# Hybrid decoder layer on 8 cores: which blocks are projected ahead of the attention, a stretch of attention without other work on four score banks, and where weights are converted

## The chip, the cores and the metric

One Trainium2 chip, all 8 of its cores. Each core runs the same program on its own half of one of four sequences, and no core talks to another. The metric is the device time of the slowest core in microseconds (us). Engines are named as the profile names them: PE (TensorE), PEld (its weight loads), DVE (VectorE), ACT (ScalarE), POOL (GpSimd), SP (SyncE, here used for DMA issue alone).

## The reference

```python
a = rms_norm(x, mix_norm_g)
u, q, k, v = split(a @ w_in)                       # 4 x 512 columns of 1024
y_pool = multiscale_pool_mixer(u, pool_w, pool_scale)   # windows 2/4/8/16
y_attn = dilated_attention_mixer(q, k, v, ...)     # 8 heads of 64, patterns
                                                   # (128,1), (512,4), (2048,16)
h = x + concat(y_pool, y_attn) @ w_out
y = h + relu(rms_norm(h, mlp_norm_g) @ w_up)**2 @ w_down    # 1024 -> 4096 -> 1024
```

x is 4 sequences of 8192 tokens of 1024 channels. The three patterns of a head share one softmax: their numerators and denominators are added and divided once.

## The kernel before

**Tokens and stages.** A core owns 4096 tokens (8 blocks of 512, numbered 4 to 11) and reads 2048 more ahead of them for keys and values (blocks 0 to 3). A block's projection is a set of groups of 8 matmuls of 128x512 (L804): `q0`..`q3`, `k0`..`k3`, `v0`..`v3` and, for owned blocks, `u0`..`u3`, so 16 groups for an owned block. After a group of q or k, ACT squares it, one matmul with `bones` (L810, called ZB below) sums the squares per head, ACT turns them into 1/rms (L962, L964), and DVE (q, L1123) or POOL (k, L1245) multiplies; SP stores the result to DRAM. v goes from its bank through DVE (L1103) into a buffer `vs` and out in one store of 768 KB per block. u goes through window sums on DVE (L1132, L1134) and POOL (L1263) and one more matmul (L816, called UM). x of a block is loaded by POOL's queue (L1230) two blocks ahead.

**Attention.** It has 384 units: two chunks of 2048 queries, 8 heads, 24 units a head. A unit is four score matmuls of 128x128 into one PSUM bank (L842), exp on ACT into `PTr` (L989), multiplication with the bias table on DVE into `PT` (L1172), and 4 or 8 matmuls with v into the four sum banks 4 to 7 (L871, L880, L883, together called PV). PE takes the units in pairs: two score steps S(i), S(i+1), then what else is due, then PV of the pair before. Scores use banks 2 and 3 in turn. `PTr` and `PT` have four buffers each. After units 15 and 23 of a head ACT takes the logarithm of the denominators (L998) and DVE copies the numerators (L1183); after each pair of heads 4 steps OY follow: ACT makes 1/denominator (L1003), and POOL multiplies (L1270). Keys, queries and values of the next head or pair are loaded back from DRAM by SP (KL, QL, VL1, VL2 in the plan), each as soon as the units that read the old ones are done: the keys of a pair of heads are 1 MB in one of two slots, the values about 3.4 MB in single buffers that are refilled part by part.

**What stands between the units.** `attention(...)` takes a list `fill` of (unit, function). Before the change it holds the last 58 groups of blocks 8 to 11, spread over units 0 to 166, in banks 0 and 1; then the first loads of output-projection and MLP weights, and from unit 194 on the first 256 items of the last stage (output projection L892, up projection L905, down projection L914), which goes on alone after unit 383 until all 576 of its groups are done.

**Conversions.** w_out, w_up and w_down come as fp32 and are turned into bf16 in DRAM by 18 DMAs on POOL's queue (L1275 to L1279, 1 MB written each), the steps CONV. `wo_bf`, `wup_bf` and `wdn_bf` are read from there by SP into a ring of 12 weight tiles of 256 KB.

**What sets the order.** `make_plan` writes one list of steps; each engine walks through the whole list and issues its own part of every step, with waits on semaphores. An engine therefore runs ahead of the list's other engines until one of its own waits stops it. A CONV step has no wait at all: POOL issues it as soon as POOL has finished what stands before it on POOL:

```python
            elif kind == "CONV":
                i = k["i"]
                if i < 2:
                    e.dma_start(out=wo_bf[i], in_=w_out[i]).then_inc(S["conv_o"], 16)
```

SP takes its DMAs in the order of the list too; a store whose data is not ready holds up every load behind it. `P.bank()` gives the PSUM bank that has been unused for longest; `pend` holds steps that are due some groups (or, during attention, some pairs of units) later.

## Time and profile before

| what | value |
|---|---|
| device time, three runs | 1718.23, 1720.83, 1910.72 us (median 1720.83) |
| span of the profiled execution, slowest core (core 5) | 1718.6 us |
| spans of the eight cores | 1697.6 to 1718.6 us |
| PE busy | 1569.9 us, 91% of the span |
| DVE, ACT, POOL busy | 819.1, 684.7, 223.0 us |
| DMA engines busy, mean | q1 (SP's and ACT's queue) 54.0%, q0 (POOL's queue) 13.3% |

The page gives the span (first to last instruction) of the profiled execution; that is also the only time that is known of this execution. It lies between the two shorter runs, 1718.23 and 1720.83 us, so a span can be compared with them as it is, to 1 or 2 us. The table of 40 slices on the page shows three parts: a projection stage with PE at 9 tenths after the start (0 to 254 us), the attention with projection groups between its units (260 to 545 us) where PE is at 7 or 8 tenths, and the last stage from 580 us on, where PE is nearly always busy.

### The profile page before, as it was taken

How to read it: one execution, taken by the hardware profiler on the slowest of the kernel's cores; microseconds unless marked ns; L12 is line 12 of the kernel's file. 1: busy time of each engine (PE TensorE's matmuls, PEld its weight loads, DVE VectorE, ACT ScalarE, POOL GpSimd, SP SyncE). 2: the span in 40 equal slices, each digit the busy share in tenths (PEclk: the TensorE clock that was granted, in tenths of full speed). 3: DMA queues.
4: the chain of work that ended last, by engine and by line, in shares of the span. 5: the costliest groups of instructions: out<-in, count | busy, mean ns of one | idle time of the engine just before them, and what ended most of it. 6: DMA issues, size and time to landing. Idle time of an engine off the chain costs nothing.

```text
span 1718.6 us, 31855 instructions; the slowest of 8 cores (1697.6 to 1718.6 us)
## 1 busy us (share of the span) xinstructions
PE 1569.9 (91%) x10256; PEld 803.1 (47%) x10256; DVE 819.1 (48%) x1297; ACT 684.7 (40%) x1181; POOL 223.0 (13%) x194
## 2 busy tenths in 40 slices
PE   3999997877877759999899999999999999999999
PEld 1444444545545534555455555544444444444444
DVE  2477764868767544444434544453332332333320
ACT  2757855655666534334432543341131131221220
POOL 1324453333333100000000000010000000000000
PEclk8989998988999879999999999999999999999999
DMA  8885359896945897767665774556766766666553
GB/s 181 180 182 126 111 133 192 161 170 126 198 133 173 232 120 237 223 188 215 172 221 148 207 231 151 170 178 179 219 189 176 227 178 178 225 174 183 172 160 116
DMA packets 167838, 306.57 MB, mean 178 GB/s; under 512 B 36608, under 2 KB 74624, under 8 KB 164800
## 3 DMA queue, kind: packets, MB, share of 16 engines
q1 hardware_dynamic: 161104, 272.61, 54.0%
q0 software_dynamic: 5280, 31.61, 13.3%
q8 instruction: 91, 1.49, 0.4%
q14 instruction: 67, 0.55, 0.1%
q10 hardware_dynamic: 1296, 0.31, 0.1%
HBM read 290.93 MB, written 64.01 MB: 207 GB/s over the span
## 4 chain that ended last, share of the span: by engine, by line
PE 80%; DMA 6%; issue 3%; ACT 3%; DVE 3%; SPq 2%; POOL 1%; another core or an unknown queue 1%; DVEq 0%; ACTq 0%; POOLq 0%
PE ps L914 26%; PE ps L905 25%; PE ps L804 13%; PE ps L892 6%; PE ps L842 4%; DMA arena<-wup_bf 2%; ACT arena L989 2%; PE ps L777 1%; DMA arena<-xT 1%; PE ps L871 1%; PE ps L883 1%; DMA ksc<-arena 1%; PE ps L880 1%; PE ps L810 1%; SPq L1356 1%
## 5 line engine op out<-in xcount | busy, mean ns | idle before, releaser
L905 PE MATMUL ps<-arena 128*128 128x512 bf16 x2048 | 455.6, 382 | 13.1 <-DMA arena<-wup_bf 13.1
L914 PE MATMUL ps<-arena 128*128 128x512 bf16 x2048 | 459.3, 380 | 0.0
L804 PE MATMUL ps<-arena 128*128 128x512 bf16 (+1 forms) x1280 | 307.1, 390 | 30.3 <-DVE arena L1111 13.9
L905 PEld LDWEIGHTS ps<-arena 128*128 128x128 bf16 x2048 | 199.6, 98 | 248.5 <-issue 20.6
L1204 DVE TENSOR_TENSOR arena<-arena 128x512 bf16<-128x512 f32 x256 | 182.9, 716 | 272.2 <-ACT arena L1023 272.0
L914 PEld LDWEIGHTS ps<-arena 128*128 128x128 bf16 x2048 | 199.4, 98 | 234.2 <-issue 3.1
L1023 ACT ACTIVATE arena<-ps 128x512 f32<-128x512 f32 x256 | 153.0, 598 | 362.4 <-PE ps L905 356.4
L1172 DVE TENSOR_TENSOR arena<-arena 128x512 bf16<-128x512 bf16 x384 | 203.4, 544 | 141.0 <-ACT arena L989 126.8
L989 ACT ACTIVATE arena<-ps 128x512 bf16<-128x512 f32 x384 | 208.0, 594 | 145.9 <-PE ps L842 137.3
L804 PEld LDWEIGHTS ps<-arena 128*128 128x128 bf16 x1280 | 124.8, 101 | 180.9 <-issue 61.6
L842 PE MATMUL ps<-arena 128*128 128x128 bf16 x1536 | 132.1, 229 | 18.6 <-ACT arena L989 10.3
L892 PE MATMUL ps<-arena 128*128 128x512 bf16 x512 | 124.0, 387 | 11.7 <-DMA arena<-mixs 11.6
L1011 ACT ACTIVATE arena<-arena 128x512 f32<-128x512 f32 x64 | 40.4, 631 | 234.1 <-DVE arena L1188 202.2
L1270 POOL TENSOR_TENSOR arena<-arena 128x512 bf16<-128x512 f32 x32 | 44.0, 1383 | 582.2 <-ACT arena L1003 582.0
L1188 DVE TENSOR_TENSOR arena<-ps,arena 128x512 f32<-128x512 f32 x64 | 44.2, 690 | 157.3 <-PE ps L892 157.3
L842 PEld LDWEIGHTS ps<-arena 128*128 128x128 bf16 x1536 | 104.6, 122 | 25.5 <-issue 24.9
L1209 DVE TENSOR_TENSOR arena<-ps,arena 128x512 f32<-128x512 f32 x64 | 44.2, 690 | 146.9 <-PE ps L914 146.9
L1245 POOL TENSOR_TENSOR arena<-arena 128x512 bf16<-128x512 f32 x48 | 66.0, 1381 | 180.8 <-ACT arena L964 155.2
L892 PEld LDWEIGHTS ps<-arena 128*128 128x128 bf16 x512 | 50.2, 99 | 72.4 <-issue 16.9
L1111 DVE TENSOR_TENSOR arena<-ps,arena 128x512 f32<-128x512 f32 x80 | 66.7, 841 | 23.8 <-PE ps L804 23.3
L1263 POOL TENSOR_TENSOR arena<-arena 128x262 f32<-128x262 f32 (+3 forms) x48 | 60.1, 1251 | 132.6 <-DVE arena L1134 128.3
L956 ACT ACTIVATE arena<-arena 128x512 bf16<-128x512 f32 x80 | 49.9, 625 | 46.3 <-DVE arena L1111 46.2
(72 smaller groups left out, 976.1 us busy)
## 6 DMA issues: line engine op xcount, KB each, us to landing
arena<-wup_bf SPq DMA_DIRECT2D x256, 256.0 KB, 3.3
arena<-wdn_bf SPq DMA_DIRECT2D x256, 256.0 KB, 3.3
arena<-wo_bf SPq DMA_DIRECT2D x64, 256.0 KB, 3.2
arena<-xT SPq DMA_DIRECT2D x8, 2048.0 KB, 9.1
out<-arena SPq DMA_DIRECT2D x64, 256.0 KB, 2.4
arena<-vsc SPq DMA_DIRECT2D x72, 192.0 KB, 5.0
arena<-vsc SPq DMA_DIRECT2D x16, 768.0 KB, 7.7
arena<-xT POOLq DMA_DIRECT2D x22, 512.0 KB, 10.4
```

The costliest lines, as they stand in the source:

```text
L804: t = e.matmul(o, lhsT=lhsT, rhs=rhs, start=kt == 0, stop=kt == 7)
L842: t = e.matmul(o, lhsT=lhsT, rhs=rhs, start=True, stop=True)
L892: t = e.matmul(bank(k["bank"]), lhsT=wring[k["wt"] % NW][:, j, :], rhs=mixb[:, j, :], start=j == 0, stop=j == 7)
L905: t = e.matmul(bank(k["bank"]), lhsT=wring[k["wt"] % NW][:, j, :], rhs=cT[:, j, :], start=j == 0, stop=j == 7)
L914: t = e.matmul(bank(k["bank"]), lhsT=wring[k["wt"] % NW][:, j, :], rhs=ffT[:, 8 * q + j, :], start=q + j == 0, stop=q == 3 and j == 7)
L989: e.activation(out=PTr[i % 4], in_=bank(b), func=AF.Exp).then_inc(S["mb%d" % b], 1)
L1023: e.activation(out=rl[k["u"] % 2], in_=bank(k["bank"]), func=AF.Relu).then_inc(S["mb%d" % k["bank"]], 1)
L1111: e.tensor_tensor(out=o, in0=x, in1=y, op=ALU.mult).then_inc(S["mb%d" % bk], 1)
L1172: e.tensor_tensor(out=PT[i % 4].rearrange("p (a b) -> p a b", a=2), in0=PTr[i % 4].rearrange("p (a b) -> p a b", a=2), in1=bass.AP(tab.ten ...
L1204: e.tensor_tensor(out=ffT[:, k["f"], :], in0=r, in1=r, op=ALU.mult).then_inc(S["ff"], 1)
L1245: e.tensor_tensor(out=zs[z % 5].rearrange("p (a r) -> p r a", r=4), in0=r4(raw[z % 4]), in1=r4(rsqk[z % 2]), op=ALU.mult).then_inc(S["z_mu ...
L1263: e.tensor_tensor(out=d, in0=a, in1=c, op=ALU.add).then_inc(S["w_b"], 1)
```

## The change

- Blocks 8 and 9 are projected wholly ahead of the attention; before, only the first 6 groups of block 8 were. The last blocks use `OWN_ORDER` too (`LAST_ORDER` is gone). `vs` has two buffers up to block 9; its second one lies where `PTr` is, so the first exp waits for the last store from it (`pt_free`).
- Blocks 10 and 11 (32 groups) are spread over units 0 to 96, in banks 0 and 1 as before.
- From unit 112 to 204 nothing stands between the units. Scores go to banks 0 to 3 in turn, and PV follows its scores by two pairs, not by one.
- The last stage's items start at unit 204, not 194.
- 9 of the 18 conversions stand in blocks 4 to 9 (`CONV_AT`); the other 9 stand at units 24, 48, 72, 96, 120, 144, 160, 176 and 192.
- OY's multiplication goes from POOL to DVE, same operands.
- Loads of weight tiles, of x for the residual and the switch of the arena to the last stage move with these: units 121 to 197.

```diff
 def vs_buffer(b):
-    return b % 2 if b < 8 else 0
+    return b % 2 if b < NBLK - 2 else 0
...
+CONV_AT = {b: (2, 10) if b % 2 else (6,) for b in range(4, NBLK - 2)}
...
-    order = LAST_ORDER if b >= 7 else OWN_ORDER if b >= 4 else (HALO_ORDER if b else FIRST_ORDER) + (["u0", "u1", "u2", "u3"] if b == 3 else [])
+    order = OWN_ORDER if b >= 4 else (HALO_ORDER if b else FIRST_ORDER) + (["u0", "u1", "u2", "u3"] if b == 3 else [])
...
+    for at16 in CONV_AT.get(b, ()):
+        put(at16 / 16, lambda: convert(P))
...
-            bank = 2 + i % 2
+            bank = (2 + i) % 4 if alone <= i < end else 2 + i % 2
...
-        for i in ((idx - 2, idx - 1) if idx >= 2 else ()):
+        upto = idx - 2 if alone <= idx < end - 2 else idx
+        for i in range(done, max(done, upto)):
...
-    for b in range(4, 8):
-        for i, t in enumerate(block_thunks(P, pend, b, "act" if b < 7 else "pool")):
+    for b in range(4, NBLK - 2):
+        for i, t in enumerate(block_thunks(P, pend, b, "act" if b < NBLK - 3 else "pool")):
...
-            if b == 7 and i == 14:
+            if b == 8 and i == 5:
...
-    fill = spread(proj[6:], 0, 166)
-    attention(P, pend, loads, fill, tuple(range(2, 122, 10)) + (132, 196, 202, 208, 214, 220))
+    fill = spread(proj, 0, 96) + [(97, early), (121, lambda: load_resid(P, 0)), (131, some_weights), (143, some_weights), (155, some_weights), (167, some_weights), (197, joined)]
+    fill += spread(items[:cut], 204, 386)
+    attention(P, pend, loads, fill, (24, 48, 72, 96, 120, 144, 160, 176, 192), 112, 204)
...
                 ew.wait_ge(S["sc"], i + 1)
+                if k["pt_free"]:
+                    ew.wait_ge(S["vst1"], k["pt_free"])
```

The order of instructions, on PE around unit 112 (L842 or L841 x8 is a pair of score steps, L871/L870, L880/L879 and L883/L882 are PV, L804 is a projection group). Before:

```order
316 L804 MATMUL ps<-arena 128x512 x8
317 L871 MATMUL ps<-arena 128x2x4x8 x16
318 L842 MATMUL ps<-arena 128x128 x8
319 L871 MATMUL ps<-arena 128x2x4x8 x16
320 L842 MATMUL ps<-arena 128x128 x8
321 L804 MATMUL ps<-arena 128x512 x8
322 L880 MATMUL ps<-arena 128x2x32 x16
323 L842 MATMUL ps<-arena 128x128 x8
324 L804 MATMUL ps<-arena 128x512 x8
325 L883 MATMUL ps<-arena 128x128 x8
```

Now, at the same units:

```order
341 L841 MATMUL ps<-arena 128x128 x8
342 L870 MATMUL ps<-arena 128x2x4x8 x16
343 L841 MATMUL ps<-arena 128x128 x16
344 L870 MATMUL ps<-arena 128x2x4x8 x16
345 L841 MATMUL ps<-arena 128x128 x8
346 L879 MATMUL ps<-arena 128x2x32 x16
347 L841 MATMUL ps<-arena 128x128 x8
348 L882 MATMUL ps<-arena 128x128 x8
```

The groups are gone from between the units, and the row of x16 is the place where four score steps follow each other and PV falls two pairs behind.

On POOL, the end of its projection work and what follows (L1245/L1254 multiplies k, L1263/L1272 are window sums, L1270 is OY's multiplication, L1279/L1280 is a conversion of w_down). Before, rows up to the end of POOL's part of the program:

```order
107 L1245 TENSOR_TENSOR arena<-arena 128x4x128
108 L1263 TENSOR_TENSOR arena<-arena 128x2x131 x2
109 L1263 TENSOR_TENSOR arena<-arena 128x2x2x131 x2
110 L1263 TENSOR_TENSOR arena<-arena 128x8x130
111 L1263 TENSOR_TENSOR arena<-arena 128x4x128
112 L1270 TENSOR_TENSOR arena<-arena 128x16x4x8 x4
113 L1279 DMA wdn_bf<-w_down 32x16384 x5
114 L1270 TENSOR_TENSOR arena<-arena 128x16x4x8 x16
```

Now:

```order
83 L1272 TENSOR_TENSOR arena<-arena 128x8x130
84 L1272 TENSOR_TENSOR arena<-arena 128x4x128
85 L1280 DMA wdn_bf<-w_down 32x16384
86 L1254 TENSOR_TENSOR arena<-arena 128x4x128 x3
87 L1280 DMA wdn_bf<-w_down 32x16384
88 L1254 TENSOR_TENSOR arena<-arena 128x4x128
89 L1280 DMA wdn_bf<-w_down 32x16384 x5
```

Row 87 is the conversion of unit 96, row 88 the last k of block 11 (its step stands at unit 98), and row 89 holds the five of units 120 to 192. Before, OY's multiplications stood between the last five and the projection work; now nothing does.

On SP at the same place (L1307 stores k, L1357/L1358 load values, L1337 queries, L1328 keys, L1364 stores OY's result, L1382 loads x for the residual):

```order
148 L1307 DMA ksc<-arena 128x512
149 L1357 DMA arena<-vsc 128x4x192
150 L1358 DMA arena<-vsc 128x768
151 L1357 DMA arena<-vsc 128x4x192
152 L1358 DMA arena<-vsc 128x768
153 L1337 DMA arena<-qsc 64x2048
154 L1328 DMA arena<-ksc 128x4096
155 L1307 DMA ksc<-arena 128x512
156 L1364 DMA mixs<-arena 128x512 x2
157 L1382 DMA arena<-xT 128x4096
```

Rows 149 to 154 belong to unit 96: the values that PV reads from units 112 and 116 on, the queries that the scores read from unit 120 on, and the keys that they read from unit 144 on. They stand behind the store of row 148, whose data POOL's row 86 makes, and POOL's row 87 follows that row at once.

## Rows read from the trace of the kernel before

**Rows 1.** The page: busy time of each engine (share of the span), instructions.

```profile
PE 1569.9 (91%) x10256; PEld 803.1 (47%) x10256; DVE 819.1 (48%) x1297; ACT 684.7 (40%) x1181; POOL 223.0 (13%) x194
```

**Rows 2.** Stretches of core 5: length, busy time of each engine, PEclk, DMA share, GB/s.

```profile
178.80:210.80 32.00, 32.00 (x150) 14.50 (x149) 23.37 (x32) 25.45 (x37) 13.92 (x12) 1.00 0.42 107
210.80:242.90 32.10, 31.89 (x149) 14.36 (x148) 19.29 (x25) 21.85 (x35) 17.73 (x13) 1.00 0.43 112
260.60:306.10 45.50, 36.08 (x334) 21.16 (x335) 23.66 (x40) 24.70 (x44) 11.02 (x10) 0.87 0.97 193
...
470.90:515.10 44.20, 32.41 (x338) 19.91 (x338) 30.46 (x50) 27.49 (x51) 13.27 (x11) 0.92 0.50 142
...
545.80:573.50 27.70, 18.59 (x261) 15.28 (x262) 21.67 (x38) 18.67 (x35) 10.66 (x8) 0.87 0.91 293
```

**Rows 3.** The same view for the score matmuls (L842) alone: first numbers are PE's.

```profile
562.60:566.60 4.00, 2.33 (x24) 1.72 (x24) 0.99 0.95 310
562.60:572.90 10.30, 4.65 (x48) 3.24 (x48) 1.00 0.89 272
```

**Rows 4.** PE at the start of the attention, in order of time.

```profile
254.09 0.38 PE L810 MATMUL ps<-arena,bones 128*128 128x512 bf16 x1
260.58 1.01 PE L842 MATMUL ps<-arena 128*128 128x128 bf16 x8 [6.11 <-DMA arena<-qsc]
```

**Rows 5.** DMAs of the whole run: size, median us from issue to landing.

```profile
vsc<-arena SPq DMA_DIRECT2D x12, 768.0 KB, 10.3
arena<-vsc SPq DMA_DIRECT2D x72, 192.0 KB, 5.0
```

**Rows 6.** POOL in order of time, 590 to 600 us.

```profile
593.64 1.34 POOL L1270 TENSOR_TENSOR arena<-arena 128x512 bf16<-128x512 f32 x1 [13.90 <-ACT arena L1003]
594.86 2.49 POOL L1279 DMA_DIRECT2D wdn_bf<-w_down  x5
```

**Rows 7.** DMA between 595 and 645 us: queues (packets, MB, share), issues and landing.

```profile
q0 software_dynamic: 235, 5.24, 90.6%
q1 hardware_dynamic: 389, 0.59, 5.1%
...
arena<-wup_bf SPq DMA_DIRECT2D x10, 256.0 KB, 35.5
arena<-xT SPq DMA_DIRECT2D x1, 2048.0 KB, 34.8
```

**Rows 8.** L1279's landing times, first the five of 594.86 to 596.86, then the earlier one of 495.4.

```profile
DMA to landing us min/median/max: 15.8/15.8/15.8
...
DMA to landing us min/median/max: 41.6/45.7/49.8
...
DMA to landing us min/median/max: 9.6/9.6/9.6
```

**Rows 9.** What PE waited for between 582 and 660 us: total, times, longest.

```profile
PE ps L905 <- DMA arena<-wup_bf: 13.1, 2, 9.6
PE ps L892 <- DMA arena<-mixs: 6.3, 1, 6.3
```

**Rows 10.** PE in order of time at the last stage's start, and the last instruction.

```profile
575.16 1.06 PE L842 MATMUL ps<-arena 128*128 128x128 bf16 x8
582.50 7.33 PE L892 MATMUL ps<-arena 128*128 128x512 bf16 x24 [6.28 <-DMA arena<-mixs]
...
1714.55 0.69 DVE L1209 TENSOR_TENSOR arena<-ps,arena 128x512 f32<-128x512 f32 x1 [6.21 <-PE ps L914]
```

**Rows 11.** DVE's multiplication of a unit, 260 to 575 us, then 659.3 to 1130 us.

```profile
L1172 DVE TENSOR_TENSOR arena<-arena 128x512 bf16<-128x512 bf16 x192 | 123.0, 664 | 47.9 <-ACT arena L989 43.1 <-PE ps L883 1.3 <-issue 0.8
...
L1172 DVE TENSOR_TENSOR arena<-arena 128x512 bf16<-128x512 bf16 x166 | 69.6, 424 | 86.4 <-ACT arena L989 79.3 <-issue 0.4
```

**Rows 12.** PE in order of time, score pairs at 573.5 and 575.2 us, with PV between.

```profile
573.48 1.04 PE L842 MATMUL ps<-arena 128*128 128x128 bf16 x8
574.31 1.06 PE L883 MATMUL ps<-arena 128*128 128x128 bf16 x8
```

39 lines of the change are left out of this document (17 added, 22 removed).

## The prediction

> **What bounds the kernel now.** I read the page first, then stretches of the slowest core, then the order of time at their borders. PE is busy for 91% of the span, DVE and ACT for less than half [rows 1], so PE's time decides, and the question is where PE idles or is slow. In the projection stage it does not: two blocks take 32.0 and 32.1 us with PE busy throughout and the granted clock at 1.00 [rows 2]. Between 260 and 515 us, where two or three projection groups' worth of work stands between the units, six stretches of 24 units each take 38.3 to 46.3 us (45.5 the first, 44.2 the last, the mean of all six 42.4) with PE busy for 31 to 36 us and the clock at 0.87 to 0.92 [rows 2]. At full clock a group takes 2.0 us with its small matmuls (32.0 / 16 [rows 2]). Two units with their PV take 1.68 us at half clock (573.48 to the next pair at 575.16 [rows 10, 12]), so 0.84 each and 0.42 at full clock. 24 units with 8.5 groups (the mean of the six stretches) thus need 24 × 0.42 + 8.5 × 2.0 = 27 us, and a third of these stretches is lost to waits and to the lower clock. The start of the last stage loses time too: PE waits 6.3 us for mixed activations and 13.1 us for weight tiles [rows 9].
>
> Why those tiles were late matters most here. POOL issued five conversions in one go at 594.86 us, directly behind a multiplication of OY [rows 6], though the list has them at units 196 to 220. A conversion has no wait, so it goes out when POOL has nothing left before it. In the 50 us that followed POOL's queue held the DMA engines for 90.6% of the time and moved 5.24 MB; SP's queue got 5.1% and 0.59 MB, and a weight tile of 256 KB took 35.5 us, x for the residual 34.8 us [rows 7]. The conversions landed about 9 us apart, the first after 15.8 us, the last 49.8 us after its issue at 596.86, at 646.7 us [rows 8]. A burst of conversions shuts SP's queue for as long as it lasts.
>
> **The change part by part.** All on core 5, against its span of 1718.6 us.
>
> *To unit 0.* 26 groups come ahead of the attention, with their small matmuls: 26 / 16 × 32.05 = 52.1 us [rows 2]. Unit 0 stood at 260.58 us after a wait of 6.1 us for queries [rows 4]; these are now loaded a block and a half earlier, so the wait goes. Late next is the first exp, which waits for the last V store of block 9: such a store takes 10.3 us [rows 5], and only three groups (5.2 us) and small matmuls follow the last v, so I charge 4 us. Together 260.6 + 52.1 − 6.1 + 4 = 310.6 us. Conversions beside the projection find the DMA engines at 0.42 and 0.43 [rows 2] and come singly; one takes 9.6 us [rows 8], which delays stores of q and k by that much, and five buffers cover it. Cover gone, it would cost up to 9.6 us once, in block 8, where the 6 MB of first loads stand too. I take 0.
>
> *Units 0 to 96.* 24 units now carry 8 groups, not 8.5, which is 0.9 us less; OY's multiplication goes to DVE, and 3 conversions stand here, not 10. A unit's multiplication on DVE takes 664 ns on average in the old stretch and 424 ns later, when POOL is quiet [rows 11], so fewer operations on POOL give some back; OY itself, 1.34 us on POOL [rows 6], I put at half of that on DVE. I take 40 us for 24 units (bounds 38.3 and 45.5): 4 × 40 = 160, unit 96 at 470.6 us.
>
> *Units 96 to 112.* No groups, two score banks: 12 such units took 10.3 us in the old trace, 0.86 each [rows 3]. 16 × 0.86 = 14; unit 112 could start at 484.6 us.
>
> *The burst.* The order on POOL shows the conversion of unit 96, one multiplication of k, then five conversions and nothing else. What paced them before, OY's multiplications, is on DVE now. So six go out within some 4 us, about 4 us after unit 96 (the k of two steps must pass ACT first), at 474.6 us. Five held the queue from 594.86 to 646.7, 51.8 us; the sixth adds 9.0: until 474.6 + 60.8 = 535.4 us. On SP the values for units 112 and 116, the queries for 120 and the keys for 144 stand behind the store of exactly that k which POOL makes just before the first of the six, so they are issued together with it. A value load, 5.0 us when the queue is free [rows 5], then lands when the burst is over: 540.4 us. PE is in order and stops at PV of unit 112: 540.4 − 484.6 = 55.8 us idle, where the old burst cost 13.1 us, because weight tiles for twelve groups had been fetched before it. Bounds: 0, if the loads slip in and later ones too, and 61 us.
>
> *Units 112 to 204.* 92 units alone. Fastest seen: 6 units in 4.0 us, 0.67 each, with the clock at 0.99 [rows 3]; slowest: 24 units in 27.7 us, 1.15 each, with a pooling block's rest beside them [rows 2]. In that slow stretch ACT was busy for 18.67 us, 0.78 a unit, pooling included. Four banks and PV two pairs behind let exp run on without a pause, and DVE has POOL out of its way, so I take 0.78, nearer to the fast row: 72 us; the ends give 62 and 106.
>
> *Last stage.* It begins with the same wait for the mixed activations, 6.3 us [rows 9]. From its first group at 582.50 us to the end at 1714.6 [rows 10] took 1132.1 us. Off go 10 units (4.5 us), the 13.1 us for tiles, since no conversion is left by then, and, my choice, 4 us of lower clock behind that wait: 1110.5. The span ends 4.0 us after the last addition.
>
> *Sum.* 484.6 + 55.8 + 72 + 6.3 + 1110.5 + 4.0 = 1733.2 us, 14.6 us more than before; the runs lie around the span, so 1733. Without the burst it would be 1677: the other parts save 41 us and the burst takes 56.
>
> Two pages of the Trainium skill were weighed; the sum above does without them. In rows 7, 628 packets were moved, 235 of POOL's queue and 389 of SP's. "DMA: Bandwidth & Descriptors" (Queues, rings and completion order) says that a DMA engine takes the queues in turn, a packet each, and that a packet typically holds 9 to 17 descriptors. By that a value load would need a few turns and be through before unit 112; this is the first rival below. The trace has a 256 KB tile at 35.5 us, which speaks against it. "TensorE: Matmul & The Clock Gate" (A second HAM failure mode) says that short idle times of PE between groups of matmuls, from cycling through PSUM banks, make its clock go up and down. The stretch alone is of that kind: the clock was 0.87 in the old one of 27.7 us, 1.00 in the 10.3 us within it. By this rule the third rival is right.
>
> **The rivals.**
> - *Value and query loads slip through, the keys do not.* For it: they are small and early. Then PE stops at unit 144, which would be due at 484.6 + 32 × 0.78 = 509.6, until the burst ends and keys, x for the residual and queries have passed, some 5 to 10 us later: 543. From there 60 × 0.78 + 6.3 + 1110.5 + 4.0 = 1167.6, in all 1711. Chance 0.12.
> - *The burst costs nothing*, because SP's loads keep their share or POOL is held up by something the order does not show. Against it: rows 6 and 7. Time 1677. Chance 0.12.
> - *The lone stretch is slow as well* (the other side): beside the burst the 92 units take 1.15 each, since at half clock PE alone needs 0.84 [rows 12] and each wait for exp lowers it again. 106 instead of 72: 1767, over 2% slower. It decides from 1.03 a unit. For it: 27.7 us for 24 units; against: that stretch had window sums and POOL beside DVE. Chance 0.09.
> - *The conversions of blocks 4 to 9 hold up stores of q, k and v until PE stands*: 3 waits of 9.6 us, 1762. Chance 0.03.
>
> **How the numbers follow.** Forecast 0.64, rivals as given. Its own range is 1715 to 1750 (40 ± 1.5 us per 24 units, 0.70 to 0.90 a unit, burst ± 8 us). A measurement of this kernel can tell about 2%, 34 us, from no change: 1686 to 1755. Below lies the second rival (0.11 of its 0.12), above the last two (0.12). The range 1682 to 1762 leaves out 0.2.
>
> **What would show it.** In the new trace: unit 0 near 311 us, unit 96 near 471; six conversions on POOL within 5 us around 475; DMA at over 0.9 with q0 at about 90% for 60 us; one PE wait of 40 us or more on a value load, in the middle of the attention; 24 lone units in 17 to 22 us afterwards at a clock above 0.9; no wait on weight tiles at the start of the last stage. The prediction is wrong if POOL's conversions stand apart, or if PE passes units 112 to 144 while they are in flight.

## The result and the profile after

The changed kernel took 1762.6 us (median of three runs, 1761.0 to 1768.4) against 1718.2 and 1720.8 of the kernel before in the same job, a ratio of 1.0255 with a 95% interval of 1.0231 to 1.0278: slower by 2.3 to 2.8%. Executions in which the cores of a die show a lower clock all through and the time is some per cent longer (1972.8 us here; with it the median is 1765.5) are left out of this median, of the table's below and of all ratios. The forecast was 1733 (1682 to 1762), so either median lies above its range.

The profiled execution took 1768.4 us; its slowest core is core 4 with a span of 1766.6 us, which is 48.0 more than the span before. On its page PE's busy time is 13.4 us less than in [rows 1], so all of the loss is idle time of PE:

```profile
PE 1556.5 (88%) x10256; PEld 801.3 (45%) x10256; DVE 829.3 (47%) x1329; ACT 691.3 (39%) x1189; POOL 164.3 (9%) x154
```

Four stretches of core 4 (columns as in [rows 2]): projection ahead of attention, block 9 of it, the stop in the attention, and 24 of the lone units:

```profile
188.00:222.00 34.00, 34.00 (x159) 15.36 (x157) 23.96 (x34) 27.75 (x41) 15.20 (x14) 1.00 0.83 166
286.00:350.00 64.00, 36.68 (x166) 15.98 (x164) 31.37 (x35) 21.73 (x35) 23.93 (x20) 0.79 0.85 201
514.10:569.20 55.10, 4.67 (x78) 4.37 (x75) 4.77 (x11) 5.49 (x11) 0.00 (x0) 0.56 0.95 123
614.70:629.00 14.30, 12.67 (x256) 11.66 (x257) 12.67 (x29) 14.20 (x29) 0.00 (x0) 1.00 0.37 98
```

Block 6 still runs with PE always busy at full clock, though the DMA engines are at 0.83 where they were at 0.42 [rows 2]. Block 9 has PE busy for 36.7 of 64 us. The lone units reach 14.3 us for 24, 0.60 each, with ACT busy all the time; the fastest six units of before had 0.67 [rows 3].

PE in order of time, at the borders (first the start, then the duration; in the bracket, the wait before it): the long wait in block 9, unit 0, unit 96, the scores from unit 112 on, PV of unit 112, unit 204, and the first group of the last stage:

```profile
326.25 0.59 PE L809 MATMUL ps<-arena,bones 128*128 128x512 bf16 x1 [26.23 <-ACT arena L955]
348.31 0.61 PE L841 MATMUL ps<-arena 128*128 128x128 bf16 x8 [0.93 <-ACT arena L967]
...
497.80 0.60 PE L841 MATMUL ps<-arena 128*128 128x128 bf16 x7 [0.41 <-ACT arena L990]
...
514.11 1.32 PE L841 MATMUL ps<-arena 128*128 128x128 bf16 x16
566.71 1.01 PE L879 MATMUL ps<-arena 128*128 128x64 bf16 x16 [50.32 <-DMA arena<-vsc]
...
642.62 0.61 PE L841 MATMUL ps<-arena 128*128 128x128 bf16 x4
654.96 5.28 PE L891 MATMUL ps<-arena 128*128 128x512 bf16 x12 [11.30 <-DMA arena<-mixs]
```

| stretch (core 4) | forecast | measured | difference |
|---|---|---|---|
| unit 0 starts | 310.6 | 348.3 | +37.7 |
| units 0 to 96 | 160 | 149.5 | -10.5 |
| units 96 to 112 | 14 | 16.3 | +2.3 |
| wait for values of unit 112 | 55.8 | 50.3 | -5.5 |
| the rest up to unit 204 | 72 | 78.2 | +6.2 |
| unit 204 to the last stage | 6.3 | 12.3 | +6.0 |
| last stage and the end | 1114.5 | 1111.6 | -2.9 |
| sum | 1733.2 | 1766.6 | +33.4 |

The burst came as described. POOL's order of time has one conversion, one product of k, and five conversions:

```profile
502.15 0.55 POOL L1280 DMA_DIRECT2D wdn_bf<-w_down  x1
504.45 1.35 POOL L1254 TENSOR_TENSOR arena<-arena 128x512 bf16<-128x512 f32 x1 [1.75 <-ACT arena L963]
505.68 2.50 POOL L1280 DMA_DIRECT2D wdn_bf<-w_down  x5
```

and the DMA view of 505 to 565 us (queue, packets, MB, share; then issues and time to landing) is that of [rows 7] again:

```profile
q0 software_dynamic: 273, 5.87, 86.7%
q1 hardware_dynamic: 794, 0.46, 3.5%
...
wdn_bf<-w_down POOLq DMA_DIRECT2D x5, 1024.0 KB, 41.0
...
arena<-vsc SPq DMA_DIRECT2D x2, 192.0 KB, 62.5
```

On SP the last of the four value loads of unit 96 took 36.00 us to issue, so the queries behind it went out at 542.28 us and the keys later still:

```profile
505.92 36.00 SPq L1358 DMA_DIRECT2D arena<-vsc  x1
```

What the forecast lacked lies ahead of unit 0. In block 9, SP in order of time: the first loads of the attention, the last value load of which alone takes 12.1 us to issue, and only then a store of q:

```profile
294.67 12.14 SPq L1358 DMA_DIRECT2D arena<-vsc  x1
306.85 0.77 SPq L1337 DMA_DIRECT2D arena<-qsc  x1
307.66 0.58 SPq L1328 DMA_DIRECT2D arena<-ksc  x1
308.34 0.42 SPq L1307 DMA_DIRECT2D qsc<-arena  x1
```

The waits of 286 to 350 us show the chain back from PE: ACT waits for POOL, POOL and DVE for the store that frees a z buffer:

```profile
PE ps L809 <- ACT arena L955: 26.2, 1, 26.2
POOL arena L1254 <- DMA qsc<-arena: 25.6, 1, 25.6
ACT arena L961 <- POOL arena L1254: 25.0, 1, 25.0
DVE arena L1124 <- DMA qsc<-arena: 24.6, 1, 24.6
```

Block 5 (142 to 190 us) has the same in small. SP had issued six loads of the bias table (512 KB each, 110 to 138 us) ahead of its stores, and POOL conversions at 111.4 and 151.7 us:

```profile
DVE arena L1124 <- DMA ksc<-arena: 11.3, 1, 11.3
PE ps L815 <- DVE arena L1145: 10.8, 1, 10.8
```

### The profile page after: what moved, and what is told of

It is laid out like the page before. It is cut to its first block, busy times and chain, and to the rows that moved or that the text cites. A ratio compares the mean times of both kernels' runs of the same rounds, so it can differ in the third digit from the quotient of the medians.

```text
span 1766.6 us, 31851 instructions; the slowest of 8 cores (1747.1 to 1766.6 us)
## 1 busy us (share of the span) xinstructions
PE 1556.5 (88%) x10256; PEld 801.3 (45%) x10256; DVE 829.3 (47%) x1329; ACT 691.3 (39%) x1189; POOL 164.3 (9%) x154
## 4 chain that ended last, share of the span: by engine, by line
PE 77%; DMA 8%; DVE 4%; issue 3%; ACT 3%; another core or an unknown queue 3%; SPq 2%; POOL 0%; DVEq 0%; ACTq 0%; POOLq 0%
PE ps L913 24%; PE ps L904 24%; PE ps L803 11%; PE ps L891 7%; PE ps L841 4%; DMA ksc<-arena 2%; DMA qsc<-arena 1%; PE ps L870 1%; PE ps L879 1%; DMA arena<-xT 1%; ACT arena L990 1%; PE ps L882 1%; DMA arena<-mixs 1%; PE ps L776 1%
## 5 line engine op out<-in xcount | busy, mean ns | idle before, releaser
L803 PE MATMUL ps<-arena 128*128 128x512 bf16 (+1 forms) x1280 | 296.2, 382 | 12.5 <-DVE arena L1112 4.9
L913 PEld LDWEIGHTS ps<-arena 128*128 128x128 bf16 x2048 | 199.0, 98 | 233.1 <-issue 0.4
L904 PEld LDWEIGHTS ps<-arena 128*128 128x128 bf16 x2048 | 198.7, 98 | 231.6 <-issue 1.0
L1213 DVE TENSOR_TENSOR arena<-arena 128x512 bf16<-128x512 f32 x256 | 177.1, 694 | 245.8 <-ACT arena L1024 245.7
L1173 DVE TENSOR_TENSOR arena<-arena 128x512 bf16<-128x512 bf16 x384 | 175.7, 470 | 187.9 <-ACT arena L990 105.3
L803 PEld LDWEIGHTS ps<-arena 128*128 128x128 bf16 x1280 | 123.9, 100 | 161.2 <-issue 28.5
L841 PE MATMUL ps<-arena 128*128 128x128 bf16 x1536 | 132.6, 229 | 15.1 <-ACT arena L990 12.1
L841 PEld LDWEIGHTS ps<-arena 128*128 128x128 bf16 x1536 | 104.7, 122 | 21.9 <-issue 21.0
L879 PE MATMUL ps<-arena 128*128 128x64 bf16 x1024 | 45.1, 199 | 69.1 <-DMA arena<-vsc 62.6
L891 PEld LDWEIGHTS ps<-arena 128*128 128x128 bf16 x512 | 50.5, 100 | 80.7 <-issue 27.4
L1254 POOL TENSOR_TENSOR arena<-arena 128x512 bf16<-128x512 f32 x48 | 65.9, 1378 | 190.4 <-ACT arena L963 164.2
L879 PEld LDWEIGHTS ps<-arena 128*128 128x128 bf16 x1024 | 41.1, 102 | 81.1 <-issue 71.9
L1112 DVE TENSOR_TENSOR arena<-ps,arena 128x512 f32<-128x512 f32 x80 | 66.9, 839 | 23.2 <-PE ps L803 21.8
L961 ACT ACTIVATE arena<-ps,small 128x512 f32<-128x512 f32 x80 | 54.7, 684 | 44.5 <-POOL arena L1254 25.0
## 6 DMA issues: line engine op xcount, KB each, us to landing
arena<-xT POOLq DMA_DIRECT2D x22, 512.0 KB, 12.1
```

What stands on the lines that cost most here:

```text
L803: t = e.matmul(o, lhsT=lhsT, rhs=rhs, start=kt == 0, stop=kt == 7)
L841: t = e.matmul(o, lhsT=lhsT, rhs=rhs, start=True, stop=True)
L879: t = e.matmul(o, lhsT=lhsT, rhs=x[:, :, par, :], start=first, stop=False, skip_group_check=True)
L891: t = e.matmul(bank(k["bank"]), lhsT=wring[k["wt"] % NW][:, j, :], rhs=mixb[:, j, :], start=j == 0, stop=j == 7)
L904: t = e.matmul(bank(k["bank"]), lhsT=wring[k["wt"] % NW][:, j, :], rhs=cT[:, j, :], start=j == 0, stop=j == 7)
L913: t = e.matmul(bank(k["bank"]), lhsT=wring[k["wt"] % NW][:, j, :], rhs=ffT[:, 8 * q + j, :], start=q + j == 0, stop=q == 3 and j == 7)
```

## The experiments

Eighteen kernels ran. All but the two made from the kernel before are the changed kernel with an edit. The table gives each one's time and its stretches on core 1, the same core throughout, found like the borders above (in us; the length ends with PE's last matmul). A profile is one execution, its core 1 isn't always the slowest, and the cores of one run can differ by 10 us and more in a stretch: the table tells where time went, the ratio tells how much. Where core 1 is not like the others, the text gives the median of all eight. In e1 and e6 core 1 is one of the cores that passed blocks 6 to 8 at a granted clock of 0.81 (see e2 and the last section).

| run | median | ratio (95% interval) | unit 0 | 0 to 96 | 96 to 204 | last stage from | its length |
|---|---|---|---|---|---|---|---|
| before | 1719.5 | 1 | 256.3 | 170.5 | 176.3 | 579.1 | 1130.9 |
| after | 1762.6 | 1.0255 (1.0231, 1.0278) | 344.8 | 147.1 | 144.7 | 648.2 | 1105.9 |
| e1_pace | 1754.9 | 1.0208 (1.0166, 1.0251) | 347.1 | 147.7 | 125.4 | 631.2 | 1101.9 |
| e2_loads | 1769.7 | 1.025 (1.0154, 1.0347) | 329.0 | 149.3 | 137.4 | 628.6 | 1103.8 |
| e3_noconv_ahead | 1767.7 | 1.0279 (1.0233, 1.0325) | 311.8 | 153.6 | 153.7 | 630.6 | 1103.6 |
| e4_oy_pool | 1750.7 | 1.0198 (1.014, 1.0256) | 334.3 | 148.3 | 133.8 | 630.8 | 1101.5 |
| e5_small | 1773.4 | 1.036 (1.0306, 1.0415) | 344.4 | 152.7 | 136.6 | 646.0 | 1104.8 |
| e6_two_banks | 1767.3 | 1.0303 (1.0262, 1.0343) | 345.5 | 147.5 | 143.2 | 644.4 | 1103.4 |
| e7_before_small | 1721.9 | 1.0048 (1.0023, 1.0072) | 253.4 | 171.8 | 178.8 | 578.9 | 1133.4 |
| e8_pace_loads | 1757.7 | 1.0244 (1.0207, 1.0281) | 334.4 | 146.8 | 130.3 | 622.5 | 1107.7 |
| e9_late_down | 1739.6 | 1.0112 (1.0074, 1.0151) | 319.7 | 150.3 | 91.5 | 579.4 | 1136.5 |
| e10_late_down_two_banks | 1746.9 | 1.0143 (1.008, 1.0206) | 306.2 | 152.7 | 97.9 | 572.3 | 1135.4 |
| e11_before_late_down | 1738.1 | 1.0108 (1.0079, 1.0138) | 254.3 | 165.9 | 177.5 | 571.8 | 1151.8 |
| e12_late_down_oy_pool | 1727.4 | 1.0056 (1.0037, 1.0074) | 318.5 | 154.5 | 99.3 | 585.8 | 1132.0 |
| e13_quiet | 1726.0 | 1.0071 (1.0043, 1.0099) | 328.1 | 144.4 | 110.9 | 594.0 | 1120.4 |
| e14_quiet_loads | 1715.1 | 1.0009 (0.9988, 1.003) | 314.4 | 147.6 | 110.7 | 583.5 | 1119.3 |
| e15_no_5_9 | 1746.2 | 1.0179 (1.0159, 1.02) | 326.1 | 155.3 | 137.1 | 630.8 | 1106.4 |
| e16_clear | 1732.4 | 1.0074 (1.0048, 1.0101) | 329.6 | 149.2 | 95.8 | 588.5 | 1127.6 |
| e17_clear_small | 1737.0 | 1.01 (1.0077, 1.0123) | 320.5 | 159.9 | 104.4 | 594.3 | 1131.5 |
| e18_spread | 1708.5 | 0.9942 (0.9922, 0.9962) | 318.1 | 152.3 | 107.6 | 587.3 | 1110.1 |

### One wait taken away at a time

**e1_pace** holds each conversion inside the attention on POOL until its unit.

```diff
             elif kind == "CONV":
                 i = k["i"]
+                if k["after"]:
+                    ew.wait_ge(S["sc"], k["after"])
```

> The nine conversions within the attention now wait on POOL for the score count of their unit, so that they can't go out in one go; nothing else differs from the changed kernel. Burst theory: PE's wait of 50 us at PV of unit 112 is gone, the six conversions stand apart, unit 112 to 120 takes 6 to 10 us instead of 55, and the whole takes 1762 - 50 = 1712 us (1705 to 1722, since single conversions will now meet value loads near units 144 and 192). Rival (the loads of unit 96 are late for another reason, their own volume): the wait stays above 30 us. Unit 0 stays at 345 us in both.

The burst was gone, but only 8 of the expected 50 us came back (1762.6 to 1754.9); units 96 to 204 gained 14 us (medians of eight cores, 142.3 and 127.9). The waits for values were now spread over the lone units (core 1, PE, 500 to 640 us):

```profile
PE ps L879 <- DMA arena<-vsc: 34.1, 3, 14.6
PE ps L891 <- DMA arena<-mixs: 10.3, 1, 10.3
```

**e2_loads** issues the attention's first loads late.

```diff
-            if b == 8 and i == 5:
+            if b == 9 and i == 14:
```

> Only the place of the first key, query and value loads (6 MB on SP) differs from the changed kernel: behind group 14 of block 9 and not group 5 of block 8. Queue theory (in block 9 the stores of q stand behind these loads on SP, and with them DVE, POOL and PE): PE's wait of 26 us in block 9 is gone, block 9 takes 32 to 36 us instead of 57; unit 0 then waits for its queries and values instead, 5 to 15 us, so that it stands at 328 us (322 to 338) and not 345; the whole 1745 (1735 to 1758). Rival (the conversions of blocks 8 and 9 hold the stores up, whatever stands before them): block 9 still takes over 48 us and unit 0 comes at 350 us or later. The burst's 50 us stays in both.

On core 1 block 9's wait was gone, but PE then waited 13.33 us for queries at unit 0, which came 16 us earlier than in the changed kernel. The time stayed all the same, and the reason is another one: cores 2, 3, 6 and 7 ran blocks 6 to 8 at a granted clock of 0.81, 38.9 us a block instead of 32 (rows in the last section), and reached unit 0 only at 352 to 356 us, against 329 to 344 on the other four. The spans were 1762 to 1773 us on the former and 1736 to 1751 on the latter; the changed kernel's, with no such core, are 1747 to 1767. The mean clock of a whole run was 0.937 to 0.941 on these four cores and 0.953 to 0.956 on the others. In a further run of e2 it was 0.955 or more on every core, and that run took 1748.7 us, within the range of the queue theory. So the late loads do help, by some 14 us, and the median of 1769.7 hides it. That the loads stood before block 9's stores is shown; that it alone cost 26 us is not.

**e4_oy_pool** moves OY's multiplication back to POOL, nothing else.

> OY's multiplication goes back from DVE to POOL; the conversions have no wait of their own. This undoes one part of the change alone. Theory: OY's waits pace POOL, so that after the last k only the conversion of unit 120 follows OY of units 98 and 100, the next ones stand behind OY of units 140 to 150 and 188; PE's wait at unit 112 falls from 50 us to at most 15, and the whole takes 1725 us (1715 to 1740). If the burst came from something else, it stays at 1762. The rival within it: OY on POOL slows DVE's multiplications in units 0 to 112 and costs 5 us or more there.

OY paces POOL again: 134 us from 96 to 204 where it was 145 (medians 137.2 and 142.3). But the time was 1750.7 and not 1725: two conversions went out together at 543.65 us on core 4, 6.7 us behind another one, and PE waited there for values, until 572.99 us:

```profile
PE ps L879 <- DMA arena<-vsc: 43.0, 3, 32.2
PE ps L891 <- DMA arena<-mixs: 13.3, 1, 13.3
```

**e8_pace_loads** joins e1 and e2.

> The changed kernel with both schedule repairs that were tried singly: each conversion inside attention waits on POOL until the unit beside which it is written has run, and the first K, Q and V loads are issued at the end of block 9 (after thunk 14) instead of at block 8, thunk 5. Singly they gave 1755 and 1770. Theory A (the two waits are separate losses): the gains add, unit 0 at about 330 us and no burst at unit 112, 1735 to 1750. Rival B (SP's queue is late behind the conversions anyhow and every repair only moves the wait to the next load): 1750 to 1765.

The median of 1757.7 is no better than that of e1 alone, as rival B said. But it does not decide between the two, because cores 2 to 7 of the profiled run again passed blocks 6 to 8 at 0.81 (core 4, then core 1):

```profile
188.00:222.00 34.00, 34.00 (x131) 14.09 (x130) 20.62 (x27) 22.32 (x32) 12.84 (x13) 0.81 0.64 124
188.00:222.00 34.00, 34.00 (x159) 15.40 (x158) 24.37 (x32) 27.28 (x42) 16.29 (x17) 1.00 0.77 149
```

The mean span of the cores that stayed at 1.00 is 1756.3 us in the changed kernel (all eight), 1738.9 in e1 (four), 1742.5 in e2 (four) and 1730.9 in e8 (cores 0 and 1): 17, 14 and 25 us less. On these cores most of both gains adds up, nearer to theory A; the lower clock took them back on the others.

**e3_noconv_ahead** takes all nine conversions from beside the projection.

```diff
-CONV_AT = {b: (2, 10) if b % 2 else (6,) for b in range(4, NBLK - 2)}
+CONV_AT = {}
...
-    attention(P, pend, loads, fill, (24, 48, 72, 96, 120, 144, 160, 176, 192), 112, 204)
+    attention(P, pend, loads, fill, tuple(range(4, 184, 10)), 112, 204)
```

(with e1's wait on POOL)

> No conversion in blocks 4 to 9; all 18 stand at every tenth unit from 4 to 174, each waiting on POOL for its unit. First loads as in the changed kernel. Conversion theory of the projection's losses: both waits (11 us in block 5, 26 us in block 9) go, unit 0 comes at 311 us as predicted. Queue theory: the 11 us of block 5 go, because single conversions delay the stores there, but in block 9 a wait of 10 to 20 us stays, since 6 MB of loads take 20 us without any conversion: unit 0 at 322 to 330 us. No burst; the fill units 0 to 96 take longer than now (150 us), 158 to 165, as each 24 units have two or three conversions. Whole: 1695 (conversion theory) or 1712 (queue theory).

Unit 0 stood at 311.8 us on core 1 (309 to 320 on the others, median 316.3, against 343.5 in the changed kernel), near the forecast's 310.6: nearly the whole loss ahead of the attention comes with the conversions beside it, though the 6 MB of loads stand where they stood. Block 9 took 39 to 45 us instead of 56 to 62 (block times here and below are of the cores whose records are complete). All of it was lost again in the attention, where 18 conversions at a distance of ten units stand before every reload, and the time was 1767.7, not 1695 or 1712.

**e15_no_5_9** leaves the five conversions of blocks 4, 6, 7 and 8 and moves only the four of blocks 5 and 9.

```diff
+CONV_AT = {4: (6,), 6: (6,), 7: (2, 10), 8: (6,)}
...
+    attention(P, pend, loads, fill, (12, 24, 36, 48, 60, 72, 84, 96, 120, 144, 160, 176, 192), 112, 204)
```

> The changed kernel with the four conversions of blocks 5 and 9 alone moved to units 12 to 96 of attention; those of blocks 4, 6, 7 and 8 and all else stay, the burst at unit 112 too. Theory A (the loss ahead of attention that was not foreseen is the conversions beside the two blocks in which bias-table or K, Q, V loads run as well): block 5 takes 36 us instead of 48, block 9 some 46 instead of 60, unit 0 at 315 to 325 instead of 345, the burst stays at 50: 1737 to 1752. Rival B (all nine ahead add up in SP's queue): unit 0 at 335 or later, 1755 or more.

1746.2, as theory A had it in sum. On core 1 block 5 took 36.3 us, as in the kernel before, where the changed kernel's took 48.2. Block 9 did not do as expected (52 to 58 us, not 46): on core 7 a wait of 22.9 us remained with no conversion in it,

```profile
PE ps L809 <- ACT arena L955: 23.2, 2, 22.9
```

so there it is the 6 MB of first loads that fill the queue, with the conversion of block 8 beside them; the loads alone do not do it (e3). (e14 below keeps one conversion in block 8 and moves the loads.)

### The share of a packet, and the banks

**e5_small** issues each conversion in rows of 1,024 elements, **e7_before_small** does so in the kernel before.

```diff
-                    e.dma_start(out=wdn_bf[i - 10], in_=w_down[i - 10])
+                    e.dma_start(out=wdn_bf[i - 10].rearrange("a (n c) -> n a c", c=1024), in_=w_down[i - 10].rearrange("a (n c) -> n a c", c=1024))
```

> The changed kernel; each of the 18 weight conversions is issued with rows of 1,024 elements instead of 4,096 (4 KB read and 2 KB written a row, four times as many rows; same bytes, same place in the order). Theory A (a transfer of SP's queue takes its turn behind whole packets of the conversion, and those are long): with smaller packets SP's loads and stores get a bigger share, so q0's lead over q1 between 500 and 570 us falls from 6.29 against some 0.8 MB, the wait at PV 112 falls from 50 us to under 30, block 9's wait of 26 us to under 15, and the time from 1765 to 1715 to 1745. Rival B (what counts is the bytes that are queued ahead, 3 MB a conversion read and written, on full DMA engines): no change, 1755 to 1775. Rival C (more descriptors cost POOL more time to write and the DMA engines more time each): conversions take longer than 10 us each, the waits grow, 1780 or more.

> The kernel before with the same smaller rows in the conversions, nothing else. Theory A (long conversion packets hold up SP's queue): the wait of 13.1 us for the first up-projection weights and the waits at V loads shrink, 1700 to 1715 against 1720. Rival B (bytes alone count): 1717 to 1723. Rival C (more descriptors cost more): 1730 or more.

The shares changed as theory A says. Core 2, 515 to 575 us:

```profile
q0 software_dynamic: 6114, 3.97, 68.7%
q1 hardware_dynamic: 2434, 5.29, 33.3%
...
wdn_bf<-w_down POOLq DMA_DIRECT2D x5, 1024.0 KB, 81.9
```

SP's queue moved 5.29 MB in 60 us where it had moved 0.46, and units 112 to 120 took 16 us on core 1 instead of 57. But the conversions of the burst now landed after 82 us, not 41 (median of the five), so they lay before the loads of units 144 and 148 too (51 us for units 144 to 168 instead of 27). Block 9 took longer as well, 61 to 67 us. The kernel was not faster, as theory A had it, but slower (1773.4): a fairer share moves the wait and costs transfer time. The kernel before, too, became slightly slower by it (1.0023 to 1.0072).

"DMA: Bandwidth & Descriptors" of the Trainium skill (Queues, rings and completion order) has the engines take the queues in turn, a packet each. The rows fit it as far as sizes go: in the burst of the changed kernel 794 packets of SP's queue passed beside 273, but they held 0.58 KB each and POOL's 21.5 (0.46 MB / 794 and 5.87 MB / 273). With the small rows POOL's shrank to 0.65 KB (3.97 MB / 6114), and the shares came together. That the turns go one for one is not shown: 794 and 273 are not equal.

**e6_two_banks** undoes the four score banks alone; **e10_late_down_two_banks** does it beside e9's placing.

```diff
-            bank = (2 + i) % 4 if alone <= i < end else 2 + i % 2
+            bank = 2 + i % 2
...
-        upto = idx - 2 if alone <= idx < end - 2 else idx
+        upto = idx
```

> The changed kernel with the four score banks of units 112 to 204 undone: scores go to two banks and the softmax sums and values of a pair of units follow at once, all through. The loads, the fill and the conversions stay as changed. Theory A (four banks take the score-to-exp round trip off TensorE in the stretch without fill): units 168 to 192 go at 0.8 us or more instead of 0.60, and the 92 units cost 15 to 25 us more where no load holds them; since loads and conversions hold them in places, the whole is 5 to 20 us slower, 1770 to 1785. Rival B (the stretch is bound by V, K and Q loads behind conversions, so the banks buy nothing): within 5 us of 1765.

> As e9_late_down, with two score banks throughout. With four and two banks beside the conversions the whole was the same. Theory A (with the loads on time the lone stretch is bound by the score-to-exp round trip, 0.79 us a unit against 0.60): units 112 to 204 take 10 to 17 us more than in e9_late_down, and so does the whole. Rival B (the V reloads bound the stretch even without conversions): within 4 us of e9_late_down.

Units 168 to 192 of core 4 in e6, at the full clock, take 19.0 us instead of 14.3 (18.8 to 19.0 on all eight cores):

```profile
615.40:634.40 19.00, 15.96 (x261) 12.91 (x258) 14.21 (x30) 16.27 (x31) 0.00 (x0) 1.00 0.44 124
```

So the four banks, with PV two pairs behind, do what they are for, 0.2 us a unit, but the stretch gives most of it back at the next load: 96 to 204 took 143.2 us with two banks and 144.7 with four, and 97.9 against 91.5 where no conversion stood in it (medians 99.5 and 96.7), less than the 10 to 17 us of theory A. The intervals of e9 and e10 overlap, so what four banks are worth for the whole is not settled; it is below 1%.

### Where the eighteen conversions stand

From here on each conversion inside the attention waits for its unit on POOL, as in e1.

**e9_late_down** puts ten at units 2 to 92, none in the lone stretch, eight behind it.

```diff
+CONV_AT = {}
...
+    attention(P, pend, loads, fill, tuple(range(2, 102, 10)) + tuple(range(206, 238, 4)), 112, 204)
```

> The changed kernel with its 18 conversions placed elsewhere: none beside projection ahead of attention, the ten of the output and up projections at units 2 to 92 in steps of ten, none in the stretch without fill, the eight of the down projection at units 206 to 234 in steps of four; each waits on POOL for its unit. Theory A (a conversion takes 3 MB of DMA traffic ahead of SP's transfers, and costs where a load or a store is waited for within some 10 us of it: projection's stores, V reloads of the lone stretch): unit 0 at 315 us, units 0 to 96 in 165, 96 to 112 in 16, units 112 to 204 in 75, the last stage from 583 and 1105 to 1115 long: 1692 to 1706, faster than the kernel before. Rival B (attention with six of sixteen block-groups ahead is slower by itself, through V reloads from the own queue): CO 0 at 610 or later, 1720 or more. Rival C (the eight late conversions hold up the weight tiles of the last stage): CO 0 at about 583, last stage 1130 or more, 1715 to 1735.

Units 96 to 204 took 91.5 us instead of 144.7, the largest single gain of all runs, but the last stage took 31 us more, and 1739.6 is 1.1% slower than before. That is rival C's mechanism, not theory A's 1692 to 1706. Core 4, PE, 598 to 740 us:

```profile
PE ps L904 <- DMA arena<-wup_bf: 18.0, 2, 12.9
PE ps L891 <- DMA arena<-mixs: 17.5, 2, 13.4
```

**e11_before_late_down** does the same to the kernel before.

> The kernel before with the same placing of conversions inside attention (ten at units 2 to 92, eight at 206 to 234, each held on POOL until its unit), nothing else. Theory A (V reloads and the first up-projection tile wait behind conversions in the kernel before too): the waits of the stretch from 96 to 204 and the wait of 13.1 us for up-projection weights shrink, 1700 to 1712 against 1716. Rival B (the late conversions hold up the weight tiles of the last stage): 1720 to 1735.

1738.1, slower by 0.8 to 1.4%: the late conversions cost its last stage 21 us (1130.9 to 1151.8) and gain nothing in 96 to 204, where projection groups still stand between the units; that these set the pace there, and no load, is likely and not tried.

**e12_late_down_oy_pool** is e9 with OY on POOL.

> As e9_late_down, with the multiplications of attention's output back on POOL. Theory A (beside paced conversions the engine of these multiplications matters little; on POOL they slow VectorE's products of the same time): within 5 us of e9_late_down. Rival B (on VectorE they stand in the way of the exponentials' products in the lone stretch): 5 to 15 us faster than e9_late_down.

1727.4 against 1739.6; the intervals of the two ratios (1.0037 to 1.0074, 1.0074 to 1.0151) just touch. OY on POOL is the better place by some 0.6%, in the range of rival B, but not where rival B has it: in the medians of eight cores units 96 to 204 took 97.6 us against 96.7 of e9, and units 0 to 96, beside the projection groups, 150.8 against 159.2. (Core 1, in the table, was the exception in both runs.)

**e13_quiet**, **e14_quiet_loads**: four conversions beside blocks 6 to 8, seven in units 4 to 80, four lone, three late, OY on POOL; e14 also has e2's late loads.

```diff
+CONV_AT = {6: (6,), 7: (2, 10), 8: (2,)}
...
+    attention(P, pend, loads, fill, (4, 14, 24, 34, 60, 70, 80, 104, 118, 164, 176, 232, 238, 244), 112, 204)
```

> The changed kernel with output multiplications on POOL and its 18 conversions put where no load or store of SP is waited for: four beside blocks 6, 7 and 8, seven at units 4 to 34 and 60 to 80, four in the lone stretch clear of the V reloads (104, 118, 164, 176), three at 232 to 244, behind the rush of up-projection tiles. Theory A (place alone decides: a conversion is free where nothing waits on SP's queue): unit 0 at 315 to 320 us, no wait at unit 52, CO 0 at 565 to 575, the last stage 1105 to 1112 long: 1675 to 1690, ratio 0.975 to 0.985. Rival B (each conversion costs some 3 us wherever it stands, as DMA traffic): 1710 to 1730. Rival C (the unsteady clock of blocks 6 to 8, 39 us a block, comes with conversions beside them): unit 0 at 335 or later, 1695 to 1715.

> As e13_quiet, with the first K, Q and V loads issued at block 9, thunk 14, instead of block 8, thunk 5. Theory A (what is left of block 9's wait without conversions, 46 us against 37, is the first loads ahead of projection's stores): block 9 takes 37 to 39 us, and the wait reappears at unit 0 in part, 2 to 8 us faster than e13_quiet. Rival B (the wait is only moved to unit 0): within 3 us of e13_quiet.

e13 gave 1726.0 and e14 1715.1, the same as the kernel before. Theory A's 1675 to 1690 failed; so did rival B of e14, as the late loads were worth 11 us here, where no burst and no stop in block 5 stood beside them and no core's clock was at 0.81 (unit 0 at 327.3 and 315.3 us, medians of eight cores). A place clear of V reloads is not free: units 168 to 192 of e14 took 23 us with two conversions beside them on core 1 (14.3 without), and in the last stage PE waited longer for the attention's output, twice (23.2 us on core 1 against 13.5 in the changed kernel; below, core 5 of e14, 576 to 704 us):

```profile
PE ps L891 <- DMA arena<-mixs: 22.2, 2, 12.1
```

**e16_clear** is e14 with an empty lone stretch, a fifth conversion ahead of the attention (two in block 6) and four at 240 to 252; **e17_clear_small** adds the small rows.

```diff
+CONV_AT = {6: (2, 10), 7: (2, 10), 8: (2,)}
...
+    attention(P, pend, loads, fill, (4, 12, 20, 28, 36, 60, 68, 76, 84, 240, 244, 248, 252), 112, 204)
```

> As e14_quiet_loads, with the places corrected by what it showed: five conversions beside blocks 6, 7 and 8, nine at units 4 to 36 and 60 to 84, none in the lone stretch, four at 240, 244, 248 and 252, behind the load of the second block of the attention output. Theory A (place decides; what e14_quiet_loads still lost is 9 us at units 168 to 192, some 7 at 112 to 144, 3 at V reloads, and 9 at the second block's output load): unit 0 at 315 us, 0 to 96 in 150, 96 to 204 in 75 to 80, CO 0 at 555 to 565, last stage 1105 to 1112: 1685 to 1697, ratio 0.98 to 0.99. Rival B (every conversion costs wherever it stands): within 5 us of e14_quiet_loads' 1717. Rival C (four conversions at 12 us each in the last stage starve the weight tiles): last stage 1125 or more, 1705 to 1720.

> As e16_clear, with the smaller rows of e5_small in the conversions. There they gave SP's queue a bigger share and cost the conversions time. Theory A (with the conversions away from waited loads a fairer share helps the stores beside blocks 6 to 9 and costs nothing): 0 to 5 us faster than e16_clear. Rival B (longer conversions reach into the loads again): 3 to 12 us slower.

In e16 rival C's mechanism came true, and 1732.4 is slower still than its 1705 to 1720. The lone stretch won 15 us, and beside the four late conversions PE had one wait of 21.3 us for down-projection tiles. With two conversions in block 6 there were waits in block 7, which took 46.5 us on core 1 instead of 31.9; unit 0 came 15 us later than in e14. PE of core 5, 683 to 790 us, then of core 1, 190 to 260 us:

```profile
PE ps L913 <- DMA arena<-wdn_bf: 21.3, 1, 21.3
...
PE ps L815 <- DVE arena L1145: 6.4, 1, 6.4
```

The small rows of e17 did not help: 1737.0, with overlapping intervals, in the range of its rival B. Unit 0 came earlier, and units 0 to 204 took longer by more.

**e18_spread** is e14 with one or two taken from each such place; so it has the late loads and OY on POOL too.

```diff
+CONV_AT = {6: (6,), 7: (2, 10), 8: (2,)}
...
+    attention(P, pend, loads, fill, (4, 12, 20, 28, 36, 58, 66, 74, 80, 118, 166, 178, 240, 250), 112, 204)
```

> As e14_quiet_loads with places between the two: four conversions beside blocks 6, 7 and 8 (one in block 6), nine at units 4 to 36 and 58 to 80, three in the lone stretch (118, 166, 178), two at 240 and 250. Theory A (a conversion costs little where the next waited transfer is over some 12 us off, and the places left cost 5 us each): unit 0 at 315, CO 0 at 575, last stage 1108 to 1114: 1695 to 1708, ratio 0.987 to 0.994. Rival B (18 conversions cost what they cost, place only says where it shows): 1715 to 1722.

1708.5, a ratio of 0.9942 (0.9922 to 0.9962): faster than both kernels, by 0.6% than the one before and, by the two ratios, by some 3% than the changed one. So there are places with which the changed order of blocks and the lone stretch win, if by little, and with OY back on POOL. The kernel before was not tried with such places, only with those of e11, so what the changed order adds to them is not shown. The rule by which such places can be found is not settled: neither "a conversion costs only where a transfer is waited for" (e13 would have been 1675 to 1690) nor "each costs the same anywhere" (e18 and e3 hold all 18 and differ by 59 us, though in OY and the loads as well) holds. Of the waits of PE on core 1 from unit 0 to the last stage (318 to 600 us), values and queries still hold 30 us, in short pieces:

```profile
PE ps L879 <- DMA arena<-vsc: 16.8, 4, 6.2
PE ps L841 <- DMA arena<-qsc: 13.0, 2, 9.6
PE ps L891 <- DMA arena<-mixs: 8.7, 1, 8.7
```

## Why the prediction was wrong, point by point

- **Direction and main mechanism: right.** The burst of six conversions, its place behind the k of unit 96, its cause (OY's multiplication had paced POOL) and its price (50.3 us against 55.8) came out. e1 and e4 show the cause: with a wait the conversions stand apart, and with OY on POOL at most two go out together. That the kernel "without the burst would be 1677" does not hold: e1 has no burst and took 1754.9. The late unit 0 is 38 us of that; most of the rest is in units 96 to 204, for which 14 + 72 = 86 us were forecast without the burst and 125 to 129 measured, because the single conversions stand before the later loads. With none in that stretch (e9) it was 91 to 106.
- **The step that failed: "Conversions beside the projection ... I take 0."** It gave 9.6 us as the price without cover; measured were 37.7 us, by which unit 0 was late. With no conversion there (e3) unit 0 stood at 309 to 320 us. By e15 the loss is at two places, block 5 (12 us, gone with its conversions) and block 9 (a wait of 26 us, of which most stays until the first loads move too, e14). Blocks 6 to 8 carry four conversions at no loss, as forecast, at least where they stand in the changed kernel (in e16 they cost block 7 some 14 us). What the estimate lacked is that SP's queue takes its transfers in order: five z buffers cover one conversion, and they nearly cover 6 MB of loads (e3), but not both together, and these loads were noted and not added up. The fourth rival (1762, a chance of 0.03) named the mechanism; its three waits of 9.6 us were two of 11 and 26. This step alone is +37.7 us where the whole sum was off by +33.4; the others cancel to about -4 only because units 0 to 96 were fast, and that is luck.
- **Units 0 to 96** were 10.5 us faster than 160. That they hold three conversions and not ten is a large part of it: with ten, paced, they took 165.8 us in e3 and 159.2 in e9 against 150.0 (medians of eight cores; on core 1 e3 cost only 6.5 us). OY on DVE gave nothing back: with OY on POOL they took 146.7 in e4, and 150.8 in e12 against e9's 159.2. It was priced wrongly at half its 1.34 us; on DVE it takes 1.30 (32 of them, shortest, median, longest):

```profile
engine op xcount: duration ns min/median/max, first and last start us, forms
L1191 DVE TENSOR_TENSOR arena<-arena x32: 1272/1296/1898, 420.2 to 1193.0; 128x512 bf16<-128x512 f32 x32
```

- **The lone stretch** was taken at 0.78 a unit. It is 0.60 where no load is awaited and the clock is full, and 0.85 with all waits but the long one (78.2 / 92), so the third rival (1.15) is refuted. With it falls "TensorE: Matmul & The Clock Gate" of the Trainium skill (A second HAM failure mode) as a guide here: four banks in turn ran at a granted clock of 1.00. The 78.2 us held 12 us of waits for values, which the forecast had put at none. So 72 came near by luck: the units are faster than it had them, and the waits were not in it.
- **Last stage:** 1111.6 us against the 1114.5 of the forecast, a gain of 24.5 us where 21.6 were forecast; the wait for mixed activations before it, taken as unchanged at 6.3, was 11.3.
- **The first two rivals** fell: no value load slipped through the burst.
- **The range** ended at 1762, 0.6 us below the median of 1762.6 and 3.5 below 1765.5; two uncosted waits of one mechanism were left outside it, because each term was bounded alone.

## What to carry to other kernels

A transfer without a wait is placed by whatever its engine waits for last, so list what paced it before you move that away. For a queue served in order, add up all that stands before the transfer that someone awaits, other queues' large packets and its own loads together, and compare the sum with the buffers' cover. When bulk transfers have to share the DMA engines with transfers that are awaited, removing one wait moves a part of it to the next; only spreading them thinly over every place with slack, the last stage included, brought the time below that of the kernel before here. And before you call a repair worthless, look at the granted clock of every core over the same stretch: here it hid the gains of e2 and e8.

## What the runs showed that was not expected

- A fixed clock below full speed under full load. In some profiled runs (e1, e2, e4, e6, e8) two to six cores ran blocks 6 to 8 with PE busy throughout at a granted clock of 0.81, 39 us a block instead of 32; they always were both cores of a pair (0 and 1, 2 and 3, 4 and 5, 6 and 7). Core 2 of e2, then core 1 of the same run, which did not, in the same stretch:

```profile
188.00:222.00 34.00, 34.00 (x131) 14.11 (x130) 20.27 (x27) 22.58 (x33) 12.70 (x12) 0.81 0.81 155
...
188.00:222.00 34.00, 34.00 (x159) 15.41 (x158) 24.23 (x32) 27.28 (x42) 16.26 (x17) 1.00 0.75 138
```

  On the cores whose records are complete it followed a wait in block 5 each time and lasted until block 9, where the wait was then shorter. In e3 and e9 to e18, which don't have that wait, no core showed it; but not every core with the wait did, and the wait is not needed: the kernel before had 0.81 for 15 us at a time on cores 4 to 7 from about 120 us on, and e7 for up to 38 us at a time between 265 and 425 us on cores 0 and 1. Why one pair falls into it and another doesn't is open.
- With rows of 4 KB instead of 16 to read, POOL's packets shrank from 21.5 to 0.65 KB, the conversions of the burst took 82 us to landing and not 41, and SP's queue moved eleven times as much in 60 us (0.46 to 5.29 MB).
- SP can be held at the issue itself: one load of 192 KB took 36.00 us to issue beside the burst and another 12.14 us behind 6 MB of loads, where most take 0.3 to 0.8.
